# Norm sums of the stick-breaking and memory heads as two rounded products each

## The chip, the cores and the metric

The kernel runs as one program on one core of a Trainium2 chip. The metric is the device time of an execution in microseconds. A change is timed against the kernel before it on the same chip.

## The reference

Two transformer-like blocks work on 256 tokens of width 1024, in float32. What matters here is in the first block: two of its three branches normalize queries and keys head by head before they use them.

```python
def rms_norm(x, g, eps=NORM_EPS):
    xf = x.astype(jnp.float32)
    y = xf * lax.rsqrt(jnp.mean(xf * xf, axis=-1, keepdims=True) + eps)
    return (y * g.astype(jnp.float32)).astype(x.dtype)
...
def stick_breaking_branch(p, q_g, k_g):
    b, t, _ = p.shape
    q, k, v = jnp.split(p, 3, axis=-1)
    q = rms_norm(split_heads(q, SB_HEADS, SB_HD), q_g).transpose(0, 2, 1, 3)
    k = rms_norm(split_heads(k, SB_HEADS, SB_HD), k_g).transpose(0, 2, 1, 3)
...
def memory_branch(q, mem, mem_g, w_kv, q_g, k_g):
    b, t, _ = q.shape
    kv = rms_norm(mem, mem_g) @ w_kv
    mk, mv = jnp.split(kv, 2, axis=-1)
    qh = rms_norm(split_heads(q, MEM_HEADS, MEM_HD), q_g)
    kh = rms_norm(split_heads(mk, MEM_HEADS, MEM_HD), k_g)
```

Stick-breaking has 8 heads of 64 features, the memory branch 4 heads of 128. The mean of the squares over a head's features is a sum over SBUF partitions.

## The kernel before, in words

Activations lie with features on the 128 partitions and the 256 tokens along the free side, so a head's sum of squares is a TensorE product of the squares with a constant matrix: ones (memory heads), or bones, two blocks of 64x64 ones (stick-breaking heads). One product of 128x512 holds two feature blocks of 256 tokens, and there are four for each branch: sqn0, sqn1, skn0, skn1 and mqn0, mqn1, mkn0, mkn1. The profile records a full float32 product as two MATMULs.

Each engine has a list of its own, written by hand, and waits on semaphores. Five of them matter:

- TensorE (PE) runs the projections. A large product is made of rounded ones (fp32r): weight and activation are each split into a rounded upper part and a rounded rest, and three products of the parts are summed (mm3). Weights come in slots of eight 128x128 blocks through a ring of eight (SyncE issues the loads); ScalarE writes a slot's upper part and VectorE its rest, and TensorE waits for the rest. These two splits are the lines with rounded tiles of 128x1024 in the profile. TensorE's order around the change: sk1, sv0 and sv1 (slots 22 to 25), the four sums sqn0 to skn1, mq0 and mq1, the scores z0 to z7 with mk0 between, mk1 and the sums over keys cs0 to cs7 (sb_sums), two of the eight parts of mv, the four sums mqn0 to mkn1, the first values, four more parts of mv, then mem_scores(0), which waits for mem_n.
- ScalarE (ACT) copies each projection out of PSUM (copy2), splits slots (split_to), takes Ln and Exp of the sums (inverse_root) and does the softplus of the stick-breaking scores (soft_log: Abs, Exp and Ln on 128x1536).
- GpSimd (POOL) squares the copies (sb_square and the loop over mq0 to mk1), and between the two it writes the rests of the normalized memory (h_m).
- VectorE (DVE) does the rests of slots, the decay products of the recurrence, scales queries and keys by the inverse norms (head_norm; for memory heads the loop that signals mem_n), copies scores out (scored), and adds up the softplus (soft).

The waits on the sums are these, of reduce_pairs (stick-breaking) and of the loop over the memory sums:

```python
ready(pe, s, n0 + u + 1)
close(mm(o[:, :], lhs, src[:, 2 * u:2 * u + 2, :], True, True), name)
...
ready(pe, "mem_sq", u + 1)
close(mm(o[:, :], ones, sqm[u], True, True), name)
```

## Time and profile before

| | |
|---|---|
| time, median of 3 runs (lowest to highest) | 1151.89 us (1151.52 to 1153.32) |
| span of the profiled execution, first to last instruction | 1149.4 us, 2.5 below that median |
| TensorE (PE) busy | 1131.6 us, 98% |
| VectorE (DVE) busy | 914.2 us, 80% |
| ScalarE (ACT) busy | 692.6 us, 60% |
| GpSimd (POOL) busy | 143.0 us, 12% |

The profile is of one execution; its total time beyond the span isn't recorded, so the median of the runs stands for it. Busy shares are means over the whole span. Times in the rows below count from the first instruction. A row's idle time, in square brackets, is that of the engine just before it, with what ended it.

### The profile page before, as it was taken

How to read it: one execution, taken by the hardware profiler on the slowest of the kernel's cores; microseconds unless marked ns; L12 is line 12 of the kernel's file. 1: busy time of each engine (PE TensorE's matmuls, PEld its weight loads, DVE VectorE, ACT ScalarE, POOL GpSimd, SP SyncE). 2: the span in 40 equal slices, each digit the busy share in tenths (PEclk: the TensorE clock that was granted, in tenths of full speed). 3: DMA queues.
4: the chain of work that ended last, by engine and by line, in shares of the span. 5: the costliest groups of instructions: out<-in, count | busy, mean ns of one | idle time of the engine just before them, and what ended most of it. 6: DMA issues, size and time to landing. Idle time of an engine off the chain costs nothing.

```text
span 1149.4 us, 23633 instructions
## 1 busy us (share of the span) xinstructions
PE 1131.6 (98%) x9384; PEld 1047.1 (91%) x9384; DVE 914.2 (80%) x1491; ACT 692.6 (60%) x1073; POOL 143.0 (12%) x121
## 2 busy tenths in 40 slices
PE   9999998999999999999999999999999999999998
PEld 8988788978899999889788999998899789999987
DVE  5989764568879999867758899997679968999963
ACT  6787954366656666634557576664355776666642
POOL 2334110000020000002102200000138131000000
PEclk9999999999999999999999999999999999999999
DMA  8743211236555555555432555555554424555552
GB/s 315 238 151 137 96 51 59 93 120 209 187 189 200 184 184 184 179 189 177 163 128 92 185 182 184 184 184 183 184 182 157 157 92 169 184 182 184 184 188 84
DMA packets 55013, 188.96 MB, mean 164 GB/s; under 512 B 6144, under 2 KB 7296, under 8 KB 54784
## 3 DMA queue, kind: packets, MB, share of 16 engines
q1 hardware_dynamic: 53312, 182.48, 45.7%
q10 hardware_dynamic: 1600, 5.05, 1.3%
q8 instruction: 74, 1.21, 0.4%
q14 instruction: 27, 0.22, 0.1%
HBM read 186.46 MB, written 1.05 MB: 163 GB/s over the span
## 4 chain that ended last, share of the span: by engine, by line
PE 80%; DVE 11%; ACT 6%; issue 3%; DMA 1%; SPq 0%; DVEq 0%; ACTq 0%
PE psA L487 71%; PE psB L487 8%; DVE rounded L1890 4%; DVE arena L1890 3%; ACT rounded L1252 2%; ACT arena L1252 2%; DVE arena L1893 2%; ACT L1252 1%; DMA arena<-in_w 1%; DVE arena L2309 0%; DVE rounded L1893 0%; PE psB L797 0%; DVE arena L2510 0%; PE psB L1184 0%; PE psB L780 0%
## 5 line engine op out<-in xcount | busy, mean ns | idle before, releaser
L487 PE MATMUL psA<-rounded,rounded 128*128 128x256 f32 (+1 forms) x7236 | 1004.9, 300 | 6.9 <-DVE rounded L1890 5.6
L487 PEld LDWEIGHTS psA<-rounded,rounded 128*128 128x128 f32 x7236 | 941.6, 191 | 62.6 <-issue 8.0
L1252 ACT ACTIVATE rounded<-arena 128x1024 fp32r<-128x1024 f32 (+2 forms) x508 | 414.6, 857 | 174.0 <-DVE arena L2256 61.9
L1890 DVE TENSOR_TENSOR rounded<-arena,rounded 128x1024 fp32r<-128x1024 f32 (+2 forms) x428 | 468.6, 1121 | 60.1 <-ACT rounded L1252 57.6
L1252 ACT ACTIVATE arena<-arena 128x256 f32<-128x256 f32 (+8 forms) x313 | 162.7, 550 | 169.6 <-DVE arena L2340 104.1
L1893 DVE SCALAR_TENSOR_TENSOR arena<-arena 128x255 f32<-128x255 f32 (+4 forms) x338 | 159.8, 516 | 12.6 <-ACT arena L1252 10.1
L1735 POOL TENSOR_TENSOR arena<-arena 128x512 f32<-128x512 f32 x50 | 67.7, 1368 | 636.5 <-DVE arena L2256 363.5
L487 PE MATMUL psB<-arena 64*64 64x64 f32 (+9 forms) x1664 | 116.4, 264 | 4.2 <-issue 2.3
L487 PEld LDWEIGHTS psB<-arena 64*64 64x64 f32 (+4 forms) x1664 | 83.0, 145 | 27.1 <-issue 17.0
L1890 DVE TENSOR_TENSOR arena<-arena 128x256 f32<-128x256 f32 (+3 forms) x148 | 80.8, 554 | 9.3 <-ACT arena L1252 7.8
L1890 DVE TENSOR_TENSOR arena<-arena,psA 128x256 f32<-128x256 f32 (+1 forms) x101 | 45.3, 449 | 50.4 <-PE psA L487 39.7
L1890 DVE TENSOR_TENSOR arena<-psA,arena 128x512 f32<-128x512 f32 x79 | 54.3, 689 | 17.4 <-PE psA L487 17.0
L1252 ACT ACTIVATE arena<-psA 128x256 f32<-128x256 f32 (+1 forms) x74 | 34.6, 474 | 51.5 <-PE psA L487 50.8
L1252 ACT ACT_TABLE_LOAD x41 | 52.6, 1283 | 2.0 <-PEq L2656 1.2
L1252 ACT ACTIVATE arena<-psB 128x512 f32<-128x512 f32 (+3 forms) x60 | 27.7, 493 | 34.1 <-PE psB L487 31.8
L1893 DVE SCALAR_TENSOR_TENSOR rounded<-arena,rounded 128x256 fp32r<-128x256 f32 x48 | 32.4, 687 | 17.5 <-ACT rounded L1252 17.5
L1890 DVE TENSOR_TENSOR arena<-psB,arena 128x512 f32<-128x512 f32 (+5 forms) x47 | 24.3, 539 | 26.7 <-PE psB L487 26.2
L1252 ACT ACTIVATE arena<-psB,arena 128x256 f32<-128x256 f32 (+1 forms) x45 | 23.5, 560 | 11.8 <-PE psB L487 6.5
L1741 POOL TENSOR_TENSOR rounded<-arena,rounded 128x256 fp32r<-128x256 f32 x24 | 21.7, 929 | 35.6 <-ACT rounded L1252 35.6
L1750 POOL TENSOR_TENSOR arena<-arena 128x512 f32<-128x512 f32 x15 | 20.4, 1359 | 1.2
L487 PE MATMUL psA<-arena 64*64 64x64 f32 (+2 forms) x384 | 14.8, 232 | 0.9 <-issue 0.7
L487 PEld LDWEIGHTS psA<-arena 64*64 64x64 f32 (+1 forms) x384 | 11.2, 139 | 2.2 <-issue 0.8
(78 smaller groups left out, 164.9 us busy)
## 6 DMA issues: line engine op xcount, KB each, us to landing
arena<-in_w SPq DMA_DIRECT2D x343, 512.0 KB, 3.5
arena<-in_mem ACTq DMA_DIRECT2D x2, 512.0 KB, 7.8
arena<-in_x ACTq DMA_DIRECT2D x1, 1024.0 KB, 4.8
out<-arena SPq DMA_DIRECT2D x8, 128.0 KB, 2.4
arena<-in_con ACTq DMA_DIRECT2D x1, 992.0 KB, 5.6
arena<-in_con ACTq DMA_DIRECT2D x1, 960.0 KB, 7.1
arena<-in_w SPq DMA_DIRECT2D x2, 256.0 KB, 3.2
arena<-in_x SPq DMA_DIRECT2D x2, 256.0 KB, 4.3
```

What stands on the lines that cost most here:

```text
L487: ins_ = nc.tensor.matmul(o, l, r, start=start, stop=stop, skip_group_check=shared)
L1252: return nc.scalar.activation(o, i, f, **kw)
L1735: return nc.gpsimd.tensor_tensor(o, a, b, ALU.mult)
L1741: nc.gpsimd.tensor_tensor(fr(x[:, c, :]), x[:, c, :], rd(upper_[:, c, :]), ALU.subtract)\
L1750: nc.gpsimd.tensor_tensor(dst[:, 0:2, :], dst[:, 0:2, :], dst[:, c, :], ALU.add)\
L1890: return V.tensor_tensor(o, a, b, op)
L1893: return V.scalar_tensor_tensor(out=o, in0=a, scalar=s, in1=b, op0=op0, op1=op1)
```

## The change

The eight sums are no longer one full product each. ScalarE squares the copied projection itself, into a rounded tile (square_upper); GpSimd squares it in full as before and then subtracts the rounded square (square_rest), which leaves a rounded rest; TensorE sums both with two rounded products into the same PSUM bank (reduce_split). Rounded copies of ones and bones are made once, by VectorE. Each sum now waits for a count of two on its semaphore, the square's and the subtraction's. To make room for the new semaphores, some names share one and wait for a higher number; this moves no instruction.

```diff
--- before.py
+++ after.py
@@ -37,6 +37,7 @@
 ORDER = (1, 2, 0)
+SQ_INCS = 7
 DECAY = float(np.exp(-0.5))

@@ -184,7 +185,13 @@
+        SHARED = {"x3": ("x1", 4), "x5": ("x1", 8), "x4": ("x2", 8)}
+        for _n, _each in (("xg_f%d", 8), ("xg_f%d_upper", 8), ("sq_f%d", SQ_INCS)):
+            for _f in (1, 2):
+                SHARED[_n % _f] = (_n % 0, _f * _each)
+
         def sem(name):
+            name = SHARED[name][0] if name in SHARED else name
             if name not in sems:
             return sems[name]

@@ -239,7 +246,7 @@
         places = [(4 * i, 4 * i + 4) for i in range(RING + HRING)] + [
-            (62.5, 78.5), (78.5, 104.5), (104.5, 160.5), (160.5, 206)]
+            (62.5, 78.5), (78.5, 104.5), (104.5, 160.5), (160.5, 206), (56.5, 57.5)]
         rounded = [nc.alloc_sbuf_tensor_at(f"rounded{i}", [P, int((b - a) * KB)], F32R,

@@ -254,7 +261,8 @@
         par = view(57.75, 1, NPAR)
-        assert NCON1 <= 9.75 * KB and NPAR <= 2.75 * KB
+        assert NCON1 <= 8.5 * KB and NPAR <= 2.75 * KB
+        onesR, bonesR = view(56.5, 1, P), view(57, 1, P)
         small = view(60.5, 1, 128)
         wgate = view(62, KD, 8)

@@ -301,6 +309,8 @@
         sqm = [view(r0 + at, 2, T) for at in (8, 10, 28, 30)]
+        sqmH = [view(base + 4 + 2 * u, 2, T) for u in range(4)]
+        sqsH = view(z1 + 24, 8, T)
         QM = view(z1 + 16, 8, 512)
         def quad(i, n, m):

@@ -405,6 +415,10 @@
+        def pair_of(x, u):
+
+            return x[u] if isinstance(x, list) else x[:, 2 * u:2 * u + 2, :]
+
         def memT(k):
             return mem_half[k // 4][:, k % 4:k % 4 + 1, :]

@@ -418,7 +432,7 @@
         def ready(eng, name, n=1):
-            eng.wait_ge(sem(name), n)
+            eng.wait_ge(sem(name), n + (SHARED[name][1] if name in SHARED else 0))

@@ -622,7 +636,7 @@
                 o = open_(name)
-                ready(pe, f"sq_{tag}", 4 if tag in ("x", "m") else 7)
+                ready(pe, f"sq_{tag}", 4 if tag in ("x", "m") else SQ_INCS)
                 for k in range(2):
                 close(last, name)

@@ -633,6 +647,14 @@
                     close(mm(o[:, :], lhs, src[:, 2 * u:2 * u + 2, :], True, True), name)
+
+            def reduce_split(names, lhs, upper_, rest, s, n0=0):
+
+                for u, name in enumerate(names):
+                    o = open_(name)
+                    ready(pe, s, 2 * (n0 + u + 1))
+                    mm(o[:, :], fr(lhs), fr(pair_of(upper_, u)), True, False)
+                    close(mm(o[:, :], fr(lhs), fr(pair_of(rest, u)), False, True), name)

@@ -737,7 +759,8 @@
             project_tok(["sv0", "sv1"], H)
-            reduce_pairs(["sqn0", "sqn1", "skn0", "skn1"], bones, sqs, "sb_sq")
+            ready(pe, "ones_r", 2)
+            reduce_split(["sqn0", "sqn1", "skn0", "skn1"], bonesR, sqsH, sqs, "sb_sq")
             project(["mq0", "mq1"], H)
             sb_scores(1)

@@ -757,8 +780,9 @@
                 o = open_(name)
-                ready(pe, "mem_sq", u + 1)
-                close(mm(o[:, :], ones, sqm[u], True, True), name)
+                ready(pe, "mem_sq", 2 * u + 2)
+                mm(o[:, :], fr(onesR), fr(sqmH[u]), True, False)
+                close(mm(o[:, :], fr(onesR), fr(sqm[u]), False, True), name)
             sb_values(0)
             mem_tok(range(2, 6))

@@ -1269,6 +1293,10 @@
+            def square_upper(s, dst, src):
+
+                A(fr(dst), src, ACT.Square).then_inc(sem(f"{s}_upper"), 1)
+
             def inverse_root(names, dst, n, s, slots=0):
                 for u, name in enumerate(names):

@@ -1345,8 +1373,13 @@
             A(pb[:, 13, :], pb[:, 13, :], ACT.Sigmoid).then_inc(sem("lora_in"), 1)
-            copy2("sq0", sbqk[:, 0:2, :])
-            copy2("sq1", sbqk[:, 2:4, :])
+            def copy_square(name, s, dst, upper_):
+
+                copy2(name, dst)
+                act.wait_ge(*freed(name))
+                square_upper(s, upper_, dst)
+            copy_square("sq0", "sb_sq", sbqk[:, 0:2, :], sqsH[:, 0:2, :])
+            copy_square("sq1", "sb_sq", sbqk[:, 2:4, :], sqsH[:, 2:4, :])
                 for name, dst, b in (("dl", SG, "w0"), ("al", AA, "a0")):

@@ -1370,9 +1403,9 @@
             A(SG, SG, ACT.Exp, scale=-DECAY).then_inc(sem("decays"), 1)
-            copy2("sk0", sbqk[:, 4:6, :])
+            copy_square("sk0", "sb_sq", sbqk[:, 4:6, :], sqsH[:, 4:6, :])
             split_to(25)
-            copy2("sk1", sbqk[:, 6:8, :])
+            copy_square("sk1", "sb_sq", sbqk[:, 6:8, :], sqsH[:, 6:8, :])
             split_to(26)
                 ready(act, "h_m_f", k + 1)

@@ -1380,8 +1413,8 @@
             inverse_root(("sqn0", "sqn1", "skn0", "skn1"), sqs, 64, "sb_inv", SLOT_END["sv1"] + 4)
-            copy2("mq0", mqk[:, 0:2, :])
-            copy2("mq1", mqk[:, 2:4, :])
+            copy_square("mq0", "mem_sq", mqk[:, 0:2, :], sqmH[0])
+            copy_square("mq1", "mem_sq", mqk[:, 2:4, :], sqmH[1])
             split_to(SLOT_END["mq1"] + 3)
             def soft_log(f):

@@ -1400,10 +1433,10 @@
             soft_log(1)
-            copy2("mk0", mqk[:, 4:6, :])
+            copy_square("mk0", "mem_sq", mqk[:, 4:6, :], sqmH[2])
             split_to(SLOT_END["mk1"] + 2)
             sb_exp(0)
-            copy2("mk1", mqk[:, 6:8, :])
+            copy_square("mk1", "mem_sq", mqk[:, 6:8, :], sqmH[3])
             split_to(SLOT_END["mv1"])
             for u, name in enumerate(("mqn0", "mqn1", "mkn0", "mkn1")):

@@ -1741,6 +1774,12 @@
+            def square_rest(s, n, upper_, sq):
+
+                ready(pool, f"{s}_upper", n + 1)
+                ready(pool, s, 2 * n + 1)
+                nc.gpsimd.tensor_tensor(fr(sq), sq, rd(upper_), ALU.subtract).then_inc(sem(s), 1)
+
             def square(tag, dst, src, u):
                 c = slice(2 * u, 2 * u + 2)

@@ -1770,6 +1809,7 @@
                 mul(sqs[:, c, :], sbqk[:, c, :], sbqk[:, c, :]).then_inc(sem("sb_sq"), 1)
+                square_rest("sb_sq", u, sqsH[:, c, :], sqs[:, c, :])
             sb_square(0, "sq0")
             ready(pool, "cum", 4)

@@ -1786,6 +1826,7 @@
                 mul(sqm[u], mqk[:, c, :], mqk[:, c, :]).then_inc(sem("mem_sq"), 1)
+                square_rest("mem_sq", u, sqmH[u], sqm[u])
             nc.gpsimd.memset(SG, 0.0).then_inc(sem("zeros"), 1)
                 for b in range(2):

@@ -1964,6 +2005,8 @@
             dve.wait_ge(sem("ld_con"), 32)
+            V.tensor_copy(fr(bonesR), bones).then_inc(sem("ones_r"), 1)
+            V.tensor_copy(fr(onesR), ones).then_inc(sem("ones_r"), 1)
             r_, k_, v_ = pb[:, 0:4, :], pb[:, 4:8, :], pb[:, 8:12, :]
                 V.tensor_scalar(K1[:, c, :], k_[:, c, :], pcol("kk", c), None, ALU.mult)\
```

On ScalarE, around the copies of mk0 and mk1 (the two of psA 128x512; 128x1536 is softplus and the exponential of the attention, rounded tiles of 128x1024 are weight slots), before:

```order
L1252 ACT_TABLE_LOAD
L1252 ACTIVATE arena<-arena 128x1536
L1252 ACTIVATE arena<-psA 128x512
L1252 ACTIVATE rounded_59<-arena 128x1024
L1252 ACTIVATE rounded_60<-arena 128x1024
L1252 ACT_TABLE_LOAD
L1252 ACTIVATE arena<-arena 128x1536
L1252 ACTIVATE arena<-psA 128x512
L1252 ACTIVATE rounded_57<-arena 128x1024
L1252 ACTIVATE rounded_58<-arena 128x1024
```

and now:

```order
L1276 ACT_TABLE_LOAD
L1276 ACTIVATE arena<-arena 128x1536
L1276 ACTIVATE arena<-psA 128x512
L1276 ACTIVATE rounded_62<-arena 128x512
L1276 ACTIVATE rounded_59<-arena 128x1024
L1276 ACTIVATE rounded_60<-arena 128x1024
L1276 ACT_TABLE_LOAD
L1276 ACTIVATE arena<-arena 128x1536
L1276 ACTIVATE arena<-psA 128x512
L1276 ACTIVATE rounded_62<-arena 128x512
L1276 ACTIVATE rounded_57<-arena 128x1024
L1276 ACTIVATE rounded_58<-arena 128x1024
```

A square of 128x512 into a rounded tile stands behind each copy and ahead of the slots that followed it. The same happens at sq0, sq1, sk0, sk1, mq0 and mq1; the number of table loads stays.

On GpSimd, from the squares of sq0 to the rests of the memory (L1735 is a product, L1783 a rest of the memory), before:

```order
L1735 TENSOR_TENSOR arena<-arena 128x512 [waits freeA3]
L1735 TENSOR_TENSOR arena<-arena 128x512 [waits freeA0]
L1777 TENSOR_TENSOR arena<-arena 128x1024 [waits freeB2,cum]
L1735 TENSOR_TENSOR arena<-arena 128x512 [waits freeA1]
L1735 TENSOR_TENSOR arena<-arena 128x512 [waits freeA2]
L1783 TENSOR_TENSOR rounded_62<-arena,rounded_63 128x256 [waits h_m_upper,fm]
L1783 TENSOR_TENSOR rounded_62<-arena,rounded_63 128x256 [waits h_m_upper] x3
L1783 TENSOR_TENSOR rounded_64<-arena,rounded_63 128x256 [waits h_m_upper] x4
```

and now:

```order
L1768 TENSOR_TENSOR arena<-arena 128x512 [waits freeA3]
L1781 TENSOR_TENSOR rounded_64<-arena,rounded_64 128x512 [waits sb_sq,sb_sq_upper]
L1768 TENSOR_TENSOR arena<-arena 128x512 [waits freeA0]
L1781 TENSOR_TENSOR rounded_64<-arena,rounded_64 128x512 [waits sb_sq,sb_sq_upper]
L1817 TENSOR_TENSOR arena<-arena 128x1024 [waits freeB2,cum]
L1768 TENSOR_TENSOR arena<-arena 128x512 [waits freeA1]
L1781 TENSOR_TENSOR rounded_64<-arena,rounded_64 128x512 [waits sb_sq,sb_sq_upper]
L1768 TENSOR_TENSOR arena<-arena 128x512 [waits freeA2]
L1781 TENSOR_TENSOR rounded_64<-arena,rounded_64 128x512 [waits sb_sq,sb_sq_upper]
L1823 TENSOR_TENSOR rounded_62<-arena,rounded_63 128x256 [waits h_m_upper,fm]
L1823 TENSOR_TENSOR rounded_62<-arena,rounded_63 128x256 [waits h_m_upper] x3
L1823 TENSOR_TENSOR rounded_64<-arena,rounded_63 128x256 [waits h_m_upper] x4
```

Behind each square stands a subtraction (L1781) that waits for ScalarE's square and for GpSimd's own; the memory's rests come behind two more of them.

## Rows read from the trace of the kernel before

**Rows 1.** The page: span, busy time, and GpSimd's sums of squares (busy, mean ns).

```profile
span 1149.4 us, 23633 instructions
...
PE 1131.6 (98%) x9384; PEld 1047.1 (91%) x9384; DVE 914.2 (80%) x1491; ACT 692.6 (60%) x1073; POOL 143.0 (12%) x121
...
L1750 POOL TENSOR_TENSOR arena<-arena 128x512 f32<-128x512 f32 x15 | 20.4, 1359 | 1.2
```

**Rows 2.** Who TensorE waited for: us in total, times, longest.

```profile
PE psA L487 <- DVE rounded L1890: 5.6, 10, 2.2
```

**Rows 3.** The chain of waits, 85 to 150 us: start, us, what, count.

```profile
by line: PE psA L487 64.3%; PE psB L487 35.8%
...
92.28 3.43 PE psB L487 x8
...
133.71 4.88 PE psB L487 x24
138.60 5.67 PE psA L487 x24
144.27 1.73 PE psB L487 x8
```

**Rows 4.** TensorE's weight loads in order of time: start, us, instruction, [idle before].

```profile
89.22 0.77 PEld L487 LDWEIGHTS psA<-rounded,rounded 128*128 128x128 f32 x4 [0.36 <-DVE rounded L1890]
```

**Rows 5.** VectorE in order of time: start, us, instruction, count, [idle before].

```profile
61.33 2.55 DVE L1890 TENSOR_TENSOR rounded<-arena,rounded 128x1024 fp32r<-128x1024 f32 x2 [1.19 <-ACT rounded L1252]
...
85.97 2.06 DVE L1890 TENSOR_TENSOR arena<-arena 128x1024 f32<-128x1024 f32 x1
87.95 1.21 DVE L1890 TENSOR_TENSOR rounded<-arena,rounded 128x1024 fp32r<-128x1024 f32 x1
...
97.62 3.11 DVE L1890 TENSOR_TENSOR rounded<-arena,rounded 128x1024 fp32r<-128x1024 f32 x2 [0.47 <-ACT rounded L1252]
...
108.17 1.95 DVE L1893 SCALAR_TENSOR_TENSOR arena<-psB,arena 128x384 f32<-128x384 f32 x4 [0.30 <-PE psB L487]
...
141.00 2.74 DVE L1893 SCALAR_TENSOR_TENSOR arena<-arena 128x512 f32<-128x512 f32 x4 [4.43 <-ACT arena L1252]
```

**Rows 6.** ScalarE in order of time, the same columns.

```profile
66.45 1.57 ACT L1252 ACTIVATE arena<-psB,arena 128x256 f32<-128x256 f32 x4 [2.18 <-PE psB L487]
...
91.62 1.29 ACT L1252 ACTIVATE arena<-psA 128x512 f32<-128x512 f32 x2 [1.67 <-PE psA L487]
...
94.22 2.42 ACT L1252 ACTIVATE arena<-psB,arena 128x512 f32<-128x512 f32 x4
...
99.85 2.19 ACT L1252 ACTIVATE arena<-arena 128x512 f32<-128x512 f32 x4
...
110.15 3.01 ACT L1252 ACTIVATE arena<-arena 128x1536 f32<-128x1536 f32 x2 [1.37 <-DVE arena L1893]
...
131.21 1.06 ACT L1252 ACTIVATE rounded<-arena 128x1024 fp32r<-128x1024 f32 x1 [0.73 <-PE psA L487]
...
134.97 2.05 ACT L1252 ACTIVATE arena<-psB,arena 128x512 f32<-128x512 f32 x3
...
139.04 1.28 ACT L1252 ACT_TABLE_LOAD   x1
```

**Rows 7.** GpSimd in order of time, the same columns.

```profile
83.30 3.64 POOL L1735 TENSOR_TENSOR arena<-arena 128x512 f32<-128x512 f32 x2 [6.91 <-ACT arena L1252]
97.23 10.36 POOL L1783 TENSOR_TENSOR rounded<-arena,rounded 128x256 fp32r<-128x256 f32 x8 [10.28 <-DVE arena L1890]
...
124.44 1.04 POOL L1735 TENSOR_TENSOR arena<-arena 128x512 f32<-128x512 f32 x1 [14.67 <-ACT arena L1252]
```

**Rows 8.** Busy us by stretch: PE, PEld, DVE, ACT, POOL; granted clock; DMA.

```profile
252.00:254.00 2.00, 2.00 (x9) 1.71 (x8) 1.65 (x4) 2.00 (x4) 0.00 (x0) 0.52 0.60 180
254.00:256.00 2.00, 2.00 (x9) 1.68 (x8) 2.00 (x3) 1.09 (x5) 0.00 (x0) 0.62 0.22 90
```

**Rows 9.** TensorE in order of time, the columns of rows 4.

```profile
251.24 0.94 PE L487 MATMUL psA<-rounded,rounded 128*128 128x512 f32 x4 [2.20 <-DVE rounded L1890]
```

## The prediction

> **What bounds the kernel now.** I read the page first: TensorE is busy 98% of the span [rows 1], so the kernel ends when TensorE has done its list, and another engine counts only where TensorE waits for it. The list of TensorE's waits comes next: the longest item is 5.6 us in 10 waits, all for VectorE's weight rests [rows 2]. From 85 to 149 us, where both groups of norm sums lie, the chain of waits holds TensorE alone [rows 3]. So a microsecond taken off TensorE there is a microsecond off the time, unless TensorE then arrives ahead of what it needs. How far ahead the others are is the question, so I looked at the engines that feed it.
>
> Three places are tight. At 89.22 us a weight load waited 0.36 us for VectorE's rest of weight slot 25 [rows 4], which ended at 87.95 + 1.21 = 89.16 [rows 5]. From 110.15 to 131.21 ScalarE shows no idle time: the softplus, its table loads and the weight splits form one string [rows 6]. That string goes on, through four logarithms and four exponentials, to VectorE's scaling of the memory queries and keys (mem_n), which ends at 141.00 + 2.74 = 143.74; TensorE starts the product that waits for it, mem_scores(0), at 144.27 [rows 3, 5]. The margin is 0.5 us.
>
> **What TensorE saves.** Four full products take 3.43 us, 0.857 each [rows 3]. A rounded product of the same 512 columns takes 5.67/24 = 0.236 [rows 3]; two of them make 0.472. Saved: 0.385 for each sum, 1.54 for the four at 92.28, 1.54 for the four at 133.71, 3.08 in all, 0.27% of the time. No row shows rounded ones as the fixed operand of a rounded square, but weights and activations of the same shape are near enough; the far bound, that the pair is no cheaper, is a rival below.
>
> **What is added.** VectorE: two copies of 128x128 ahead of K1. An operation of 1024 columns took 1.21, so two of 128 stay well below the 1.19 that VectorE waits for ScalarE at 61.33 [rows 5]: nothing, and some 0.3 by their columns if that wait were gone. The merged semaphores change numbers only: nothing.
>
> ScalarE: eight squares of 128x512. Four exponentials of that shape took 2.19, 0.55 each in a row, four logarithms that read PSUM 2.42, 0.61 each [rows 6]. A square follows a copy that it must wait out, so it can't overlap it; I take 0.64, with bounds of 0.55 and 0.7. The table loads stay as many as before, so there is nothing for these. For each pair it is 1.3 us. That of sq0 and sq1 is covered by the 2.18 us that ScalarE waits at 66.45, that of sk0 and sk1 by the 1.67 at 91.62, that of mq0 and mq1 by the 1.37 at 110.15 [rows 6]; without a cover each would make the string 1.3 later. For mk0 and mk1 nothing covers: 1.3 us go into the busy string.
>
> GpSimd: eight subtractions of 128x512, 1.04 to 1.36 us in rows of that shape [rows 1, 7]. Its own time is free: it idles 10.28 us before 97.23 and 14.67 before 124.44 [rows 7]. What it does to VectorE is not. While the squares of sk0 and sk1 ran (83.30 to 86.94), a 128x1024 operation of VectorE took 2.06 us; the next, without GpSimd, 1.21 [rows 5, 7]. So one GpSimd product of 1.04 us cost VectorE 0.85, which I take; bounds are 0 (they fall into VectorE's pauses) and 1.36 (the longest subtraction, all of it).
> The Trainium skill's page SBUF — State Buffer, section "Who interferes with whom", says that a VectorE instruction with two SBUF inputs and a GpSimd instruction that reads SBUF shut each other out for a whole instruction. By that rule each subtraction would cost VectorE 1.04 or more, two of them 2.1 instead of 1.7, and my result would be 0.4 us later.
>
> **Where this lands.** Step 1, the projection of values: the rest of sk0 falls between VectorE's slots 24 and 25, so slot 25, for which TensorE was already waiting, is 0.9 late. TensorE enters the four sums at 93.2, leaves them at 95.1 instead of 95.7, and is 0.6 ahead.
> Step 2: the second rest brings VectorE 1.7 late at its decay products, and with them GpSimd's memory rests (97.23 before). VectorE has pauses of 0.47 and 0.30 ahead of the scores' copies [rows 5], so these come 0.9 to 1.1 late, and so does ScalarE's softplus, which waited 1.37 for them at 110.15. I take 1.1. Behind it are queued two weight splits, both softplus halves and the copy of mk0.
> Step 3: ScalarE's string is then late by 1.1 + 1.3 = 2.4. It gets back what it used to wait for TensorE: 0.73 at 131.21, and in the logarithms and output copies from 134.97 to the table load at 139.04. These took 4.07; four unhindered logarithms take 2.42 [rows 6] and two output copies, half as wide, about 0.6, so 1.0 of it was waiting, now gone since TensorE's sums are 1.54 shorter. Late: 2.4 − 1.7 = 0.7.
> Step 4: mem_n ends at 144.4 instead of 143.74, and mem_scores(0) starts at about 144.45 instead of 144.27. TensorE has lost all 3.08 us that it saved: 0.9 at slot 25; what is left of the first 1.54, 0.6, and the 0.2 that the late softplus itself costs, at the sums over keys that need it; and the second 1.54, which comes after them, ahead of mem_scores(0).
> Step 5: from there on the program is the old one at an equal start. Sum: −3.08 + 0.9 + 0.8 + 1.54 = +0.2. The profiled span of 1149.4 becomes 1149.6; the median of the runs, 1151.9, lies 2.5 above that span, so I forecast 1152.1: no change.
>
> Ends of this case: with no hold-up of VectorE, the string is late by 1.3 − 1.7 = −0.4, mem_n ends at 143.3, and 0.9 us are won: 1151.0. With 1.36 for each subtraction, the softplus starts 2.7 − 0.8 = 1.9 late, 0.8 more than I take: 1152.9.
>
> **Rivals.** *TensorE's clock falls (slower).* A wait of 2.20 us at 251.24 was followed by granted clocks of 0.52 and 0.62 in the two 2 us windows behind it, 1.2 GHz for most of them [rows 8, 9], which cost 2 × 0.48 + 2 × 0.38 = 1.7 us. The wait of some 1.5 us that I expect ahead of mem_scores(0) is not much shorter. From about 2.2 us on, which the late end above gives if TensorE is held up less before, add 1.7: 1153.8. Against it: by my sum the wait is shorter.
> The Trainium skill's page TensorE: Matmul & The Clock Gate, "What's actually happening", says the half-speed state is the default and activity lifts it; by that a long enough pause in a dense stretch costs the same 1.7 again.
>
> *ScalarE's string is not late (faster).* If the squares and rests all hid, the string would start at 110.15 and lose its 1.7 us of waiting: mem_n at 142.0, TensorE arriving at 141.2, so 2.2 of the 3.08 us are kept: 1149.7. For it speaks that GpSimd idles throughout; against it, that for mk0 and mk1 no idle time of ScalarE is left in the rows. It also shows that even a lucky outcome wins no more than 0.2%.
>
> *The pair is not cheaper.* If each rounded product took half of 0.857, nothing is saved and slot 25 is still 0.9 late. ScalarE then gets back 1.7 − 0.9 = 0.8 of its 2.4, mem_n ends 1.6 later, at 145.3, and mem_scores(0) starts 1.1 later than before: 1153.0. The 24 products at 0.236 speak against it.
>
> **How the numbers follow.** The forecast's case has 0.66, the clock 0.16, the string in time 0.12, the pair not cheaper 0.06. This kernel can be told from no change at about 0.2%, 2.3 us. Faster by more: only the third case with some luck besides (the old clock fall at 251 not coming back, 1.7), 0.07. Slower by more: the clock's fall on top of the forecast's late end, 0.8 + 1.7 = 2.5, 0.08. The rest, 0.85, is within 0.2%. The range takes in the forecast's ends, half the case in time and the clock's fall: 1150.3 to 1154.0.
>
> **What would show it.** In the new profile: eight rounded products in about 1.9 us in each place; longer VectorE operations around 84 to 91 us and a wait for slot 25 of about 1.2; no idle time on ScalarE from 110 to 140; a new TensorE wait of 1 to 2 us just ahead of mem_scores(0), ended by VectorE. I am wrong if TensorE runs through to mem_scores(0) without a wait, or if a half-speed stretch follows it.

## The result and the profile after

The change made the kernel slower: 1156.78 us as the median of 6 runs (1153.99 to 1158.05), against 1151.03 (1148.89 to 1153.32) for the kernel before on the same chip. The recorded ratio is 1.0037, 95% interval 1.0023 to 1.0052; the two medians by themselves would give 1.0050. The forecast was 1152.1, no change, in a range up to 1154.0. What came is a loss of more than 0.2%, to which the prediction had given 0.08.

TensorE is busy as long as before to within a microsecond; VectorE, ScalarE and GpSimd are busy longer, and an item that [rows 1, 2] did not have stands third among TensorE's waits. The page of the kernel after:

```profile
span 1155.0 us, 23659 instructions
...
PE 1130.9 (98%) x9384; PEld 1047.6 (91%) x9384; DVE 920.3 (80%) x1493; ACT 697.4 (60%) x1081; POOL 159.3 (14%) x129
...
L1781 POOL TENSOR_TENSOR rounded<-arena,rounded 128x512 fp32r<-128x512 f32 x8 | 14.3, 1786 | 1.1
```

Who TensorE waited for, kernel after (us in total, times, longest):

```profile
PE psA L501 <- DVE rounded L1931: 8.0, 15, 2.2
...
PE psB L501 <- DVE arena L2021: 2.4, 1, 2.4
...
PE psB L501 <- ACT arena L1276: 0.9, 2, 0.7
```

Line 2021 (1978 before) is VectorE's pair of maxima that empties the two PSUM banks of kn0 and kn1, the norm sums of the recurrence's keys. lora_rates(1), 16 small products, writes into these banks next. To see where the time goes I lay TensorE's order of time of both kernels side by side, at the starts of the same groups of products. After (start, us, instruction, count, [idle before, ended by]):

```profile
46.53 5.99 PE L501 MATMUL psA<-rounded,rounded 128*128 128x256 f32 x48 [0.31 <-DVE rounded L1931]
...
67.61 3.13 PE L501 MATMUL psA<-rounded,rounded 128*128 128x256 f32 x24
73.12 4.55 PE L501 MATMUL psB<-arena 64*128 64x256 f32 x16 [2.38 <-DVE arena L2021]
77.11 17.55 PE L501 MATMUL psA<-rounded,rounded 128*128 128x256 f32 x108
95.57 3.06 PE L501 MATMUL psA<-rounded,rounded 128*128 128x512 f32 x12 [0.92 <-DVE rounded L1931]
...
112.35 1.58 PE L501 MATMUL psB<-arena 64*128 64x256 f32 x16
...
118.74 3.14 PE L501 MATMUL psA<-rounded,rounded 128*128 128x256 f32 x24 [0.25 <-DVE rounded L1931]
122.35 1.98 PE L501 MATMUL psB<-arena 128*128 128x512 f32 x4 [0.48 <-DVE arena L1934]
124.97 3.10 PE L501 MATMUL psA<-rounded,rounded 128*128 128x256 f32 x24 [0.63 <-DVE rounded L1931]
...
137.64 3.01 PE L501 MATMUL psA<-rounded,rounded 128*128 128x512 f32 x12
140.48 1.98 PE L501 MATMUL psB<-rounded,rounded 128*128 128x512 f32 x8
143.12 1.52 PE L501 MATMUL psB<-arena 128*64 128x256 f32 x16 [0.66 <-ACT arena L1276]
...
150.22 1.97 PE L501 MATMUL psB<-arena 128*128 128x256 f32 x8
```

The same view of the kernel before, rows that were not shown ahead:

```profile
45.27 5.99 PE L487 MATMUL psA<-rounded,rounded 128*128 128x256 f32 x48 [0.31 <-DVE rounded L1890]
...
69.41 3.06 PE L487 MATMUL psB<-arena 64*128 64x256 f32 x16
72.11 8.14 PE L487 MATMUL psA<-rounded,rounded 128*128 128x256 f32 x65
...
107.14 1.58 PE L487 MATMUL psB<-arena 64*128 64x256 f32 x16
...
130.70 3.01 PE L487 MATMUL psA<-rounded,rounded 128*128 128x512 f32 x12
...
144.11 1.89 PE L487 MATMUL psB<-arena 128*128 128x256 f32 x8
```

The first row is the common mark: nothing that the change touches stands ahead of it, and it moves from run to run by itself (46.31 in an experiment on the old kernel), so the 1.26 us between 45.27 and 46.53 are not the change's. From mark to mark, after minus before:

| stretch | before | after | difference |
|---|---|---|---|
| mark to the end of lora_rates(1) | 26.84 | 30.58 | +3.74 |
| to the first scores (holds the stick-breaking sums) | 35.03 | 35.24 | +0.21 |
| to the first two parts of mv | 23.56 | 25.29 | +1.73 |
| to mem_scores(0) (holds the memory sums) | 13.41 | 12.58 | −0.83 |
| mark to mem_scores(0) | 98.84 | 103.69 | +4.85 |

These stretches are a finer measure than the time. Where the same work stands in a stretch, the profiles of the experiments repeat it within 0.03 us (the second takes 35.02, 35.02, 35.03 and 35.04 in e1, e5, e6 and e11). From mem_scores(0) to the last instruction all thirteen profiles take 1004.6 to 1007.2 us, in no order that follows the edits (before 1005.3, after 1004.8).

**The first stretch** has none of the eight sums in it, and yet makes three quarters of the loss. TensorE, ready at 70.7, waits 2.38 us, and the 16 products then take 4.55 instead of 3.06. The windows of the kernel after (columns of rows 8) show why:

```profile
70.00:72.00 2.00, 0.74 (x7) 0.54 (x5) 2.00 (x6) 1.17 (x2) 0.00 (x0) 1.00 0.35 143
72.00:74.00 2.00, 0.88 (x8) 0.76 (x8) 1.91 (x5) 0.00 (x0) 0.00 (x0) 1.00 0.00 0
74.00:76.00 2.00, 2.00 (x8) 1.53 (x6) 2.00 (x4) 1.57 (x5) 0.00 (x0) 0.63 0.00 0
76.00:78.00 2.00, 2.00 (x7) 1.64 (x7) 1.76 (x4) 0.89 (x2) 0.16 (x1) 0.52 0.00 0
```

Behind the pause the granted clock is 0.63 and 0.52, 1.2 GHz for most of the two windows, as behind the wait at 251 before [rows 8, 9]. Of the 3.74 us, 2.38 are the wait and 1.36 nearly all the slower products. The slow clock lasts until 78 (0.53 from 77 to 78, 1.00 from 78 to 79), past the end of this stretch at 77.11: by the two windows it costs 2 × 0.37 + 2 × 0.48 = 1.7 us in all, and the +0.21 of the second stretch is what is left of its tail, for that stretch takes 35.02 in e1 below, where the clock stays up. VectorE, kernel after, in that place:

```profile
63.26 3.44 DVE L1931 TENSOR_TENSOR rounded<-arena,rounded 128x1024 fp32r<-128x1024 f32 x2 [1.59 <-ACT rounded L1276]
66.62 5.07 DVE L1934 SCALAR_TENSOR_TENSOR arena<-arena 128x256 f32<-128x256 f32 x8
71.61 1.40 DVE L2021 TENSOR_SCALAR arena<-psB 128x512 f32<-128x512 f32 x2
```

and GpSimd, kernel after:

```profile
63.34 2.27 POOL L1781 TENSOR_TENSOR rounded<-arena,rounded 128x512 fp32r<-128x512 f32 x1
65.61 1.98 POOL L1768 TENSOR_TENSOR arena<-arena 128x512 f32<-128x512 f32 x1
67.74 1.29 POOL L1781 TENSOR_TENSOR rounded<-arena,rounded 128x512 fp32r<-128x512 f32 x1
```

VectorE before (its first row is in [rows 5], at 61.33):

```profile
63.80 4.03 DVE L1893 SCALAR_TENSOR_TENSOR arena<-arena 128x256 f32<-128x256 f32 x8
67.75 1.40 DVE L1978 TENSOR_SCALAR arena<-psB 128x512 f32<-128x512 f32 x2
```

With the 1.26 taken off, VectorE begins its two splits 0.67 late (ScalarE squares sq0 before it writes the slots' upper parts), takes from there 0.89 longer to the memory's gains and 1.04 longer over them, both beside GpSimd's rests of sq0 and sq1, and comes to the maxima 2.6 late. Before, it had ended them at 69.15, 0.26 us ahead of TensorE's 69.41. That margin was all there was: 2.6 − 0.26 = 2.34, about the wait of 2.38.

**The third stretch** loses 1.73 us, 1.36 of it in three waits that the view shows, of 0.25, 0.48 and 0.63. There, too, VectorE (first fence) runs beside GpSimd (second), which squares mq0 and mq1 and writes their rests:

```profile
116.35 2.33 DVE L1931 TENSOR_TENSOR rounded<-arena,rounded 128x1024 fp32r<-128x1024 f32 x1
118.61 3.09 DVE L1934 SCALAR_TENSOR_TENSOR arena<-arena 128x256 f32<-128x256 f32 x3
```

```profile
116.31 1.29 POOL L1781 TENSOR_TENSOR rounded<-arena,rounded 128x512 fp32r<-128x512 f32 x1
117.56 2.03 POOL L1768 TENSOR_TENSOR arena<-arena 128x512 f32<-128x512 f32 x1
119.72 1.29 POOL L1781 TENSOR_TENSOR rounded<-arena,rounded 128x512 fp32r<-128x512 f32 x1
```

The same split took 1.21 before and the same three operations 1.27, together 2.9 us less:

```profile
110.04 1.21 DVE L1890 TENSOR_TENSOR rounded<-arena,rounded 128x1024 fp32r<-128x1024 f32 x1
111.17 1.27 DVE L1893 SCALAR_TENSOR_TENSOR arena<-arena 128x256 f32<-128x256 f32 x3
```

### The profile page after: what moved, and what is told of

Same layout as the page of the kernel before. It is cut to its first block, busy times and chain, and to the rows that moved or that the text cites. A ratio compares the mean times of both kernels' runs of the same rounds, so it can differ in the third digit from the quotient of the medians.

```text
span 1155.0 us, 23659 instructions
## 1 busy us (share of the span) xinstructions
PE 1130.9 (98%) x9384; PEld 1047.6 (91%) x9384; DVE 920.3 (80%) x1493; ACT 697.4 (60%) x1081; POOL 159.3 (14%) x129
## 3 DMA queue, kind: packets, MB, share of 16 engines
q8 instruction: 74, 1.21, 0.4%
HBM read 186.46 MB, written 1.05 MB: 162 GB/s over the span
## 4 chain that ended last, share of the span: by engine, by line
PE 72%; DVE 14%; ACT 9%; issue 4%; DMA 1%; ACTq 0%; SPq 0%; DVEq 0%
PE psA L501 65%; PE psB L501 6%; DVE rounded L1931 5%; ACT arena L1276 4%; DVE arena L1931 4%; ACT rounded L1276 4%; DVE arena L1934 3%; ACT L1276 2%; DMA arena<-in_x 1%; DVE arena L2352 0%; DVE rounded L1934 0%; PE psB L821 0%; DVE arena L2553 0%; PE psB L1208 0%; PE psB L804 0%
## 5 line engine op out<-in xcount | busy, mean ns | idle before, releaser
L1276 ACT ACTIVATE rounded<-arena 128x1024 fp32r<-128x1024 f32 (+2 forms) x516 | 418.8, 853 | 174.1 <-DVE arena L2299 61.1
L1934 DVE SCALAR_TENSOR_TENSOR arena<-arena 128x255 f32<-128x255 f32 (+4 forms) x338 | 162.5, 524 | 10.5 <-ACT arena L1276 8.0
L501 PE MATMUL psB<-arena 64*64 64x64 f32 (+8 forms) x1648 | 110.9, 261 | 8.4 <-issue 3.0
L1781 POOL TENSOR_TENSOR rounded<-arena,rounded 128x512 fp32r<-128x512 f32 x8 | 14.3, 1786 | 1.1
```

The lines of the kernel that those rows point to most:

```text
L501: ins_ = nc.tensor.matmul(o, l, r, start=start, stop=stop, skip_group_check=shared)
L1276: return nc.scalar.activation(o, i, f, **kw)
L1781: nc.gpsimd.tensor_tensor(fr(sq), sq, rd(upper_), ALU.subtract).then_inc(sem(s), 1)
L1934: return V.scalar_tensor_tensor(out=o, in0=a, scalar=s, in1=b, op0=op0, op1=op1)
```

## The experiments

The eleven experiments were timed in five rounds each beside the kernel before; the row of the kernel after is the result above. "Position" is the start of mem_scores(0) behind the mark above, in the one profiled execution of each kernel; before it is 98.84.

| kernel | position | to before | ratio, 95% interval |
|---|---|---|---|
| after | 103.69 | +4.85 | 1.0037 [1.0023, 1.0052] |
| e1: kn maxima early | 99.71 | +0.87 | 1.0009 [1.0000, 1.0019] |
| e2: sq sums in full | 99.89 | +1.05 | 1.0013 [1.0003, 1.0022] |
| e3: memory sums alone split | 98.08 | −0.76 | 0.9989 [0.9978, 1.0000] |
| e4: before, kn maxima early | 98.81 | −0.03 | 0.9999 [0.9988, 1.0011] |
| e5: no rests of sq0, sq1 | 100.05 | +1.21 | 1.0015 [1.0007, 1.0024] |
| e6: no squares of sq0, sq1 on ScalarE | 101.98 | +3.14 | 1.0033 [1.0020, 1.0046] |
| e7: e1, sk sums in full | 97.66 | −1.18 | 0.9992 [0.9983, 1.0002] |
| e8: no squares or rests on GpSimd | 97.20 | −1.64 | 0.9990 [0.9981, 0.9999] |
| e9: e7, first values later | 97.11 | −1.73 | 0.9994 [0.9984, 1.0003] |
| e10: e3, first values later | 97.55 | −1.29 | 0.9986 [0.9977, 0.9995] |
| e11: e1, memory sums in full | 98.63 | −0.21 | 0.9997 [0.9988, 1.0007] |

**e1 and e4.** On VectorE the two maxima are moved ahead of the eight memory gains that the rests stretch; e1 does it to the kernel after, e4 to the one before.

```diff
-            for k in range(KD):
-                stt(memT(k)[:, 0, :], memT(k)[:, 0, :], pcol("mg", k), rstdm, ALU.mult, ALU.mult)\
-                    .then_inc(sem("h_m_f"), 1)
...
+            for k in range(KD):
+                stt(memT(k)[:, 0, :], memT(k)[:, 0, :], pcol("mg", k), rstdm, ALU.mult, ALU.mult)\
+                    .then_inc(sem("h_m_f"), 1)
```

> The changed kernel with one swap on VectorE: the two maxima that empty the PSUM banks of kn0 and kn1 come ahead of the eight memory gains. Theory A (the banks: VectorE, held up by the first two subtractions and by late weight slots, empties them 3.8 us late; TensorE waits 2.4 us there and the clock falls behind it for another 1.4 or so): the wait and the fall go, 1153.0, ratio to before 1.0017. Rival B (the loss lies further on, at slot 25, the scores and the ScalarE string, and a wait removed here is only made later): 1156 or more, ratio 1.0045. Rival C (1.3 us of it come from x landing later at the start, by the layout of the program): 1.3 above before remain in all four kernels with the changed layout.

> The kernel before with the same swap on VectorE as in the first run, to see what the swap does by itself. Theory A: TensorE had no wait there, so nothing: 1151.0, ratio 1.000 within 0.001. Rival B says the same. If it is faster by 1 us or more, the swap's gain in the first run is partly its own.

TensorE's order of time in e1:

```profile
70.54 3.06 PE L501 MATMUL psB<-arena 64*128 64x256 f32 x16
```

No wait, no slower products behind it, and 3.98 of the 4.85 us are back. The swap by itself (e4) is worth nothing. So the late maxima are the cause of the first stretch's loss. The third theory of the expectation, 1.3 us from the program's layout, falls with e4, which has the old layout and the mark at 46.31, and with e3 below, which has the new one and isn't slower. Two rows of e1 also show what GpSimd holds up and what it doesn't: VectorE's maxima, which read PSUM, and then the first gain, which has two inputs in SBUF,

```profile
66.50 1.41 DVE L2018 TENSOR_SCALAR arena<-psB 128x512 f32<-128x512 f32 x2
...
67.95 1.25 DVE L1934 SCALAR_TENSOR_TENSOR arena<-arena 128x256 f32<-128x256 f32 x1
```

beside a product of GpSimd and then the second rest:

```profile
65.48 2.00 POOL L1768 TENSOR_TENSOR arena<-arena 128x512 f32<-128x512 f32 x1
67.62 1.30 POOL L1781 TENSOR_TENSOR rounded<-arena,rounded 128x512 fp32r<-128x512 f32 x1
```

The maxima took 1.41 beside the product as they took 1.40 without; the gain took 1.25 where one of a row of eight takes 0.50. The Trainium skill's page SBUF — State Buffer, section "Who interferes with whom", says just this: a VectorE instruction with two SBUF inputs contends with a GpSimd instruction that reads SBUF; one with at most one SBUF input doesn't, outside VectorE's two-port modes. These rows agree with it.

**e2 and e3.** Which sums matter: e2 leaves sqn0 and sqn1 as before and splits the other six, e3 splits the memory's four alone. e3 in the main (e2 does the same to sqn0 and sqn1 alone):

```diff
-            reduce_split(["sqn0", "sqn1", "skn0", "skn1"], bonesR, sqsH, sqs, "sb_sq")
+            reduce_pairs(["sqn0", "sqn1", "skn0", "skn1"], bones, sqs, "sb_sq")
...
-            copy_square("sq0", "sb_sq", sbqk[:, 0:2, :], sqsH[:, 0:2, :])
-            copy_square("sq1", "sb_sq", sbqk[:, 2:4, :], sqsH[:, 2:4, :])
+            copy2("sq0", sbqk[:, 0:2, :])
+            copy2("sq1", sbqk[:, 2:4, :])
...
-            copy_square("sk0", "sb_sq", sbqk[:, 4:6, :], sqsH[:, 4:6, :])
+            copy2("sk0", sbqk[:, 4:6, :])
...
-            copy_square("sk1", "sb_sq", sbqk[:, 6:8, :], sqsH[:, 6:8, :])
+            copy2("sk1", sbqk[:, 6:8, :])
...
-                square_rest("sb_sq", u, sqsH[:, c, :], sqs[:, c, :])
```

> The changed kernel, but sq0 and sq1 are summed as before (no square on ScalarE, no subtraction on GpSimd, one full product each); the other six sums stay split. Theory A: the wait for the banks and the clock's fall go as in the kernel with the swap, 0.8 us of TensorE's saving are lost: 1153.5, ratio 1.002. Rival B: 1156, ratio 1.0045.

> Only the four memory sums are split, the four stick-breaking sums as before. Theory A: nothing is late before the string; the string gets 1.3 longer and gets 1.7 back, so 0.9 to 1.5 us are won: 1150, ratio 0.999. Rival B: the string's 1.3 and the holding up of VectorE cost: 1152 to 1153, ratio 1.0015.

Without the work on sq0 and sq1 (e2) the first stretch is 0.13 us longer than before and not 3.74; what stays is 0.36 in the second and most of the third stretch's loss, 1.39. The memory sums alone (e3) gain 0.76 of their 1.54 us, and the one new wait is 0.67 at the first values.

**e5 and e6.** Both halves of the added work on sq0 and sq1 fall into the same microseconds: ScalarE's squares delay the slots, GpSimd's rests stretch VectorE. e5 takes away the rests and keeps the squares, e6 the other way round. So that TensorE's work stays the same, it sums the square twice in e5 and GpSimd's difference twice in e6; these norms come out as other numbers. First e5 on GpSimd, then e6 on ScalarE:

```diff
-                square_rest("sb_sq", u, sqsH[:, c, :], sqs[:, c, :])
+                if u >= 2:
+                    ready(pool, "sb_sq_upper", u + 1)
...
-            copy_square("sq0", "sb_sq", sbqk[:, 0:2, :], sqsH[:, 0:2, :])
-            copy_square("sq1", "sb_sq", sbqk[:, 2:4, :], sqsH[:, 2:4, :])
+            copy2("sq0", sbqk[:, 0:2, :])
+            copy2("sq1", sbqk[:, 2:4, :])
```

> The changed kernel without GpSimd's two subtractions for sq0 and sq1; ScalarE still squares them, and TensorE takes the rounded square twice in place of square and rest (so these two norms come from double sums). Theory A1 (at the banks of kn0 and kn1 GpSimd's subtractions do most: of VectorE's 2.6 us of lateness 0.7 come from ScalarE's square ahead of two weight slots, 1.9 from the two subtractions): TensorE waits about 0.4 us there, the clock stays up, 1.5 us over before remain: ratio 1.0012. Rival A2 (ScalarE's squares make the lateness): a wait above 1.5 us stays, ratio 1.003 or more.

> The other half: ScalarE doesn't square sq0 and sq1; GpSimd multiplies and subtracts as in the changed kernel (it subtracts the copy, not a rounded square, so these two norms come from other numbers), and TensorE takes two rounded products of that. A1: VectorE is 1.9 us late, TensorE waits 1.6 to 1.8 us; if the clock falls behind a wait of that length too, ratio 1.003, if not 1.0018. A2: no wait to speak of, ratio 1.001.

Without the rests the maxima come early enough (VectorE in e5, with its mark at 46.35) that the wait is 0.27 us:

```profile
69.31 1.40 DVE L2030 TENSOR_SCALAR arena<-psB 128x512 f32<-128x512 f32 x2
```

Without the squares it is still 2.17 (TensorE's order of time in e6, then its windows there):

```profile
72.48 3.06 PE L501 MATMUL psB<-arena 64*128 64x256 f32 x16 [2.17 <-DVE arena L2029]
```

```profile
72.00:74.00 2.00, 1.52 (x10) 1.19 (x11) 1.96 (x4) 0.38 (x2) 0.00 (x0) 1.00 0.00 0
74.00:76.00 2.00, 2.00 (x14) 1.82 (x13) 2.00 (x4) 2.00 (x6) 0.00 (x0) 1.00 0.00 0
```

So the rests make the wait, and more of it than was expected of them alone. The two causes don't add: without ScalarE's square VectorE begins its splits 0.66 earlier, but then they meet all of the first subtraction and take 3.82 from start to start instead of 3.36, so that removing the square returns only 0.2. And the wait of 2.17 was followed by no fall of the clock, where the 2.38 was; by its position e6 is 1.71 us ahead of the kernel after.

**e7 and e11.** With the maxima early, e7 puts skn0 and skn1 back to full products, e11 the four memory sums. e7 in the main:

```diff
-            reduce_split(["sqn0", "sqn1", "skn0", "skn1"], bonesR, sqsH, sqs, "sb_sq")
+            reduce_split(["sqn0", "sqn1"], bonesR, sqsH, sqs, "sb_sq")
...
-            copy_square("sk0", "sb_sq", sbqk[:, 4:6, :], sqsH[:, 4:6, :])
+            copy2("sk0", sbqk[:, 4:6, :])
```

e11 in the main:

```diff
-                ready(pe, "mem_sq", 2 * u + 2)
-                mm(o[:, :], fr(onesR), fr(sqmH[u]), True, False)
-                close(mm(o[:, :], fr(onesR), fr(sqm[u]), False, True), name)
+                ready(pe, "mem_sq", u + 1)
+                close(mm(o[:, :], ones, sqm[u], True, True), name)
```

> A version that could beat both: the swap on VectorE, sq0 and sq1 and the four memory sums split, sk0 and sk1 summed as before. Theory A with the second part seen in the runs so far (the subtractions of sk0 and sk1 hold VectorE up in its decay products and eat what the four stick-breaking sums save): no wait for slot 25, nothing late at the scores; 0.77 won at sqn0 and sqn1, 0.8 at the memory sums: ratio 0.9986. Rival (the memory sums' subtractions for mq0 and mq1 hold VectorE up at the scores): ratio 1.000.

> All four stick-breaking sums split, the memory sums in full as before, VectorE's kn maxima early. Open is what makes TensorE's three waits between the scores and the sums over keys (0.23, 0.49 and 0.63 us with all sums split and the maxima early; one of 0.34 with sk0 and sk1 in full; none with the memory sums alone split). Theory (they need both: the rests of sk0 and sk1 make VectorE some 1.3 late, and the rests of mq0 and mq1, gone here, take it 2 to 3 us more between the two halves of the scores): VectorE's slot and three memory gains there take 1.2 and 1.3 us again, the waits of 0.49 and 0.63 are gone, mem_scores(0) starts 99.0 to 99.4 us behind its mark (before 98.84), time 1.000 to 1.001 of before. Rival (the rests of sk0 and sk1 alone make them): the waits stay at 0.4 or more each, mem_scores(0) at 100.2 to 100.7, time 1.0015 or more.

In e7 the wait for slot 25 is gone, of the three behind it one of 0.34 is left, and the position is 2.05 us earlier than in e1. In e11 the wait for slot 25 is still there (1.09), but the three behind it are gone, and the position is 1.08 earlier than in e1. VectorE's order of time in e11, in the place of the third stretch:

```profile
112.15 1.90 DVE L1929 TENSOR_TENSOR rounded<-arena,rounded 128x1024 fp32r<-128x1024 f32 x1
113.97 1.27 DVE L1932 SCALAR_TENSOR_TENSOR arena<-arena 128x256 f32<-128x256 f32 x3
```

The three operations take 1.27 again; the split, 1.90, is still hit by the plain squares, which so make 0.7 of the 2.9 us above. The position is somewhat better than expected, and TensorE has no wait left there. So the full loss of the third stretch needs both: the work on sk0 and sk1, which brings VectorE and GpSimd late to the scores, and that on mq0 and mq1, which then takes 2.2 more. e7 and e11 take out ScalarE's squares together with the rests; that the squares alone don't make these waits is shown by e8 below, which keeps all of them. Stick-breaking sums alone (e11): −0.21; memory sums alone (e3): −0.76; all together (e1): +0.87. The whole is 1.8 us worse than its parts.

**e8.** GpSimd has no part in the eight sums any more: it makes neither the rests nor the full squares that the kernel before has too. TensorE takes the rounded square twice, so these norms, too, are other numbers.

```diff
-                mul(sqs[:, c, :], sbqk[:, c, :], sbqk[:, c, :]).then_inc(sem("sb_sq"), 1)
-                square_rest("sb_sq", u, sqsH[:, c, :], sqs[:, c, :])
...
-                mul(sqm[u], mqk[:, c, :], mqk[:, c, :]).then_inc(sem("mem_sq"), 1)
-                square_rest("mem_sq", u, sqmH[u], sqm[u])
```

> The price of ScalarE and TensorE alone: all eight squares on ScalarE and all eight pairs of rounded products stay, GpSimd makes neither the full squares nor the rests (TensorE takes the rounded square twice, so all eight norms come from double sums). If GpSimd's hold on VectorE eats the saving: no wait at the banks, none at slot 25; 3.1 saved, less 0.7 where the values wait for ScalarE's logarithm: ratio 0.998. Rival (ScalarE's squares eat it, in its busy string): ratio 1.000 or more.

All waits for VectorE up to the memory sums are gone but one of 0.20, and a new limit shows (TensorE's order of time in e8):

```profile
135.91 1.52 PE L501 MATMUL psB<-arena 128*64 128x256 f32 x16 [1.61 <-ACT arena L1281]
```

The first values write into the bank of mqn0, which ScalarE's logarithm empties. TensorE would be 1.64 + 1.61 = 3.25 us ahead of before, about what the sums save; ScalarE's string, with its squares of mk0 and mk1, hardly comes earlier with it (its logarithms start 89.36 behind the mark, before 89.70). So 1.64 is kept and the rest is waited away.

**e9 and e10.** That wait can be moved out of the way: TensorE does two parts of mv more ahead of the first values, and ScalarE copies the values' outputs behind the four exponentials. e9 is e7 with this edit, e10 is e3 with it.

```diff
+            mem_tok(range(2, 4))
             sb_values(0)
             sb_values(1)
-            mem_tok(range(2, 6))
+            mem_tok(range(4, 6))
...
-            sb_out(0)
-            sb_out(1)
             for u, name in enumerate(("mqn0", "mqn1", "mkn0", "mkn1")):
                 act.wait_ge(*freed(name))
                 A(sqm[u], sqm[u], ACT.Exp, scale=-0.5).then_inc(sem("mem_inv"), 1)
+            sb_out(0)
+            sb_out(1)
```

> The memory sums split, the sums of sq0 and sq1 split, those of sk0 and sk1 in full, VectorE's kn maxima early, and now two parts of mv (3 us) ahead of the first values sb_values(0), with ScalarE's output copies behind the four exponentials. Theory (the 0.67 us that TensorE still waits at sb_values(0) is for a bank that ScalarE's logarithm must empty, and nothing else is late there): that wait is gone, mem_inv ends 0.6 us earlier, mem_scores(0) starts 0.67 earlier against its mark than without this edit (96.99 instead of 97.66 us behind it, 1.85 ahead of before), time 0.9984 to 0.9992 of before. Rival (ScalarE's copies now delay something behind them, or mem_n is the next limit): a new wait of 0.3 to 0.7 us at mem_scores(0) or at the later values, and the ratio stays at 0.999 or above.

> Only the memory sums split, all stick-breaking sums as before, with the same later values. Theory: the 0.67 us wait at sb_values(0) is gone, so that all but a little of the memory sums' 1.54 us is kept: mem_scores(0) at 97.4 us behind its mark (before 98.84), ratio 0.9982 to 0.9990. Rival: the wait moves to mem_scores(0), mark 98.1, ratio 0.9989 as without the edit.

The wait is gone in both, and the positions are 0.55 (e9) and 0.53 (e10) earlier than without the edit, 0.12 and 0.15 less than expected. The view shows no new wait, but TensorE starts mem_scores(0) 0.14 us behind the end of mem_n in both (in e10 141.38 + 2.74 = 144.12), and the mv products ahead of it take 3.13 to its start where the same number behind the memory sums took 2.81. So mem_n is likely the next limit, as the rival of e9 has it. TensorE in e10 at the first values and at mem_scores(0):

```profile
139.68 1.52 PE L501 MATMUL psB<-arena 128*64 128x256 f32 x16
...
144.26 1.96 PE L501 MATMUL psB<-arena 128*128 128x256 f32 x8
```

Of the versions that compute the same norms, e10 is the only one whose interval lies clear of 1: 0.14% faster, median 1149.94 against 1151.45 (e3's just reaches 1; e8 is clear of it with other norms). e9 stands earlier at mem_scores(0), but its ratio of 0.9994, above the 0.9984 to 0.9992 expected, can't be told from e10's or from 1.

## Why the prediction was wrong

- **Savings on TensorE: right.** The eight rounded products at 98.46 are followed at 100.28, 1.82 us later: 0.46 for the pair where 0.472 was forecast and the full product took 0.857 [rows 3]. In e3 the fourth stretch is 0.83 shorter with a wait of 0.67 in it, so the four memory sums save 1.50; 1.54 was forecast.
- **The step that failed: the cover of the work on sq0 and sq1.** The prediction says that it "is covered by the 2.18 us that ScalarE waits at 66.45". For ScalarE that held: its next group starts at 67.71 (the row below), 66.45 with the 1.26 taken off. But the rule that a GpSimd operation costs VectorE time was in the same text, with its price, and was applied to sk0 and sk1 alone: step 1 begins with the rest of sk0, and the rests of sq0 and sq1 stand in the sum at nothing, without a reason. For sq0 and sq1 VectorE's margin was never looked up. It was the 0.26 us between the end of the maxima at 69.15 and lora_rates(1) at 69.41, in no row that the prediction read. With the tail of the slow clock this step is 3.98 of the 4.85 us, which is what e1 gives back; e2 and e5 show it too.

```profile
67.71 1.57 ACT L1276 ACTIVATE arena<-psB,arena 128x256 f32<-128x256 f32 x4 [1.51 <-PE psB L501]
```

- **The price for one rest, 0.85, was some 20% small.** Against e5, which has none of the two, the maxima in the kernel after come 2.1 us later, 1.06 for each; the 2.1 for two that the prediction set beside its 1.7 is what came. The rests are also longer than the 1.04 to 1.36 that I took for them from the products' rows: 1.79 in the mean.
- **VectorE's two copies, put at nothing, cost a little.** In e2 and e3, where nothing else of the change stands ahead, the maxima come 0.28 us later than before and the first stretch is 0.13 longer. The copies push K1, and with it three GpSimd products, some 0.27 later; that these products then meet VectorE's splits is likely, but no run has the copies alone.
- **Step 1 (slot 25 late): right.** The wait is 0.92, forecast "about 1.2". In e1, with the clock up, it is 1.08. The first saving of 1.54 is lost by the first scores: the second stretch takes 35.02 in e1 and 35.03 before.
- **Step 2 (scores' copies 1.1 late): right for the first half, wrong for the second.** The first copies come 1.3 late behind the mark at lora_rates(1). The second are 4.1 late, since GpSimd, itself late, now does mq0 and mq1 between the two halves. Again two rests whose price on VectorE was not put into the sum. Behind lora_rates(1) and up to the memory sums it had −1.54 + 0.9 + 0.8 = +0.2; measured are 0.21 + 1.73 = +1.94, or −0.01 + 1.71 = +1.70 in e1, without the slow clock. e7 and e11 show that the full loss takes both pairs.
- **Steps 3 and 4: the place was off.** mem_n ends at 150.07 and TensorE starts mem_scores(0) at 150.22, so the limit forecast there was nearly reached, but the wait stands earlier: 0.66 at the first values, for a bank that ScalarE's logarithm empties. Of the second saving, forecast as lost, 0.83 is kept. e8 shows that ScalarE's string is the next limit, as steps 3 and 4 have it. That e1, without the late maxima, ends at +0.87, not far from the forecast's +0.2, is partly luck: 1.5 too little up to the memory sums stands against 0.83 too much behind them. The sign that went with step 4, a wait of 1 to 2 us just ahead of mem_scores(0) ended by VectorE, didn't come.
- **The rival of the clock** has the right mechanism, a pause and then products at 1.2 GHz, and the right price (1.7 by the windows, as forecast), but was tied to mem_scores(0) and given 0.16. No rival had the late maxima.
- **The rival of the pair that is not cheaper** fell with the first point, that of the string in time with the waits above.

## What to carry over

A cost that one engine puts on another has to be followed to every place where the work is added, and at each place the margin of the engine that is held up has to be read: here the idle time of the engine that does the work was the wrong number, and 0.26 us on VectorE the right one. Work on GpSimd is not free because GpSimd idles; ask which VectorE operations with two inputs in SBUF run beside it, and which PSUM bank or weight slot they free next. And sums that gain apart (−0.2 and −0.8 us) can lose together (+0.9), when each uses up the slack that hid the other.

## What was not expected of the hardware

- Beside VectorE, a rest of 128x512 on GpSimd takes 1.29 us at 119.72, among operations of 128x256, and 2.27 at 63.34, among splits of 128x1024. The plain product takes 1.03 at 115.13 and 2.03 at 117.56, while VectorE's split there grows from 1.21 to 2.33. Each side can slow the other.
- A wait of one length doesn't always bring the clock down. At lora_rates(1) 2.38 did and 2.17 (e6) didn't; at the wait of 2.19 to 2.20 that all kernels have and that ends between 250 and 258 us, the clock fell in before [rows 8, 9], after, e2, e3, e6, e9 and e10, and stayed up in e1, e4, e5, e7, e8 and e11. Where it stays up, TensorE runs into a new wait of 0.60 to 0.65 for VectorE's slots just behind. And from mem_scores(0) to the end both sorts take 1004.6 to 1007.2 us, so that the fall there, which the prediction priced at 1.7 by its windows, shows no price in the span. What decides whether the clock falls was not settled.
